# A gate scaling moved from VectorE to GpSimd in three feed-forward phases of a decoder trunk

**Profile.** How to read it: one execution, slowest core, us unless ns; L and a number is a source line. 1 busy time by engine, 2 the same in 40 slices (tenths; PEclk the granted TensorE clock), 3 DMA queues, 4 the chain that set the end, 5 groups by cost and what they waited for, 6 DMA issues and landing times.

```text
span 1924.4 us, 31064 instructions
## 1 busy us (share of the span) xinstructions
PE 1910.0 (99%) x12089; PEld 1681.9 (87%) x12089; DVE 1327.6 (69%) x1508; ACT 808.4 (42%) x1081; POOL 484.1 (25%) x377
## 2 busy tenths in 40 slices
PE   9999999999999999999999999999999999999998
PEld 8888888888877899998888999998887789999887
DVE  5544433368877799999436799996346599999723
ACT  5432222245355444445224444444235464444423
POOL 1312220011914044332010243331011015433100
PEclk9999999999999999999999999999999999999999
DMA  6243323335220333332344433323351133333321
GB/s 199 88 132 109 87 82 97 94 113 168 88 74 23 88 88 109 109 109 79 102 114 136 119 97 109 109 80 106 105 200 45 44 88 91 105 109 89 130 99 66
DMA packets 313983, 196.28 MB, mean 102 GB/s; under 512 B 18543, under 2 KB 304896, under 8 KB 313394
## 3 DMA queue, kind: packets, MB, share of 16 engines
q1 hardware_dynamic: 309872, 182.29, 32.9%
q10 hardware_dynamic: 3138, 9.79, 1.5%
q0 software_dynamic: 896, 3.16, 0.5%
HBM read 188.75 MB, written 6.46 MB: 101 GB/s over the span
## 4 chain that ended last, share of the span: by engine, by line
PE 85%; DVE 6%; POOL 3%; DMA 2%; issue 1%; ACT 1%; SPq 0%; DVEq 0%; ACTq 0%; POOLq 0%
PE ps L707 27%; PE ps L708 26%; PE ps L709 26%; POOL tri_tmp L3436 1%; POOL tri L3438 1%; DMA raw<-in_ffn_w_gate_up 1%; DVE w_lo L2310 1%; PE ps L1531 1%; DVE w_lo L2418 1%; PE ps L1505 1%; DVE rstd L2325 1%; DVE gate_up L2630 0%; DVE hid_lo L2647 0%; PE ps L1516 0%; PE ps L946 0%
## 5 line engine op out<-in xcount | busy, mean ns | idle before, releaser
L707 PE MATMUL ps<-x_hi,w_hi 128*128 128x256 f32 (+1 forms) x1790 | 596.4, 333 | 3.7 <-DVE w_lo L2425 1.9
L709 PE MATMUL ps<-x_hi,w_lo 128*128 128x256 f32 (+1 forms) x1790 | 586.8, 328 | 0.0
L708 PE MATMUL ps<-x_lo,w_hi 128*128 128x256 f32 (+1 forms) x1790 | 586.7, 328 | 0.0
L707 PEld LDWEIGHTS ps<-x_hi,w_hi 128*128 128x128 f32 x1790 | 340.5, 190 | 39.6 <-issue 3.8
L1596 ACT ACTIVATE w_hi<-raw 128x2048 fp32r<-128x2048 f32 (+2 forms) x116 | 192.9, 1663 | 429.0 <-PE ps L709 428.1
L2310 DVE TENSOR_TENSOR w_lo<-raw,w_hi 128x2048 fp32r<-128x2048 f32 (+2 forms) x115 | 249.4, 2168 | 174.0 <-ACT w_hi L1596 174.0
L709 PEld LDWEIGHTS ps<-x_hi,w_lo 128*128 128x128 f32 x1790 | 340.4, 190 | 29.9
L708 PEld LDWEIGHTS ps<-x_lo,w_hi 128*128 128x128 f32 x1790 | 340.7, 190 | 27.0 <-issue 0.5
L1666 ACT ACTIVATE w_hi<-sums 128x1024 fp32r<-128x1024 f32 (+1 forms) x129 | 135.9, 1054 | 210.1 <-POOL sums L3333 107.2
L707 PE MATMUL ps<-t_x,w_hi 128*128 128x256 f32 x768 | 218.4, 284 | 2.2 <-ACT rstd L1618 2.2
L708 PE MATMUL ps<-t_x,w_hi 128*128 128x256 f32 x768 | 217.3, 283 | 0.0
(11 more groups left out here) (385 smaller groups left out, 2835.8 us busy)
## 6 DMA issues: line engine op xcount, KB each, us to landing
raw<-in_ffn_w_gate_up SPq DMA_DIRECT2D x174, 512.0 KB, 5.0
raw<-in_ffn_w_down SPq DMA_DIRECT2D x48, 384.0 KB, 4.0
raw<-in_ffn_w_down SPq DMA_DIRECT2D x48, 320.0 KB, 3.3
raw<-in_gdn_w_in SPq DMA_DIRECT2D x26, 512.0 KB, 4.8
raw<-in_ffn_w_down SPq DMA_DIRECT2D x20, 512.0 KB, 4.3
raw<-in_w_out SPq DMA_DIRECT2D x16, 512.0 KB, 4.5
raw<-in_kv_w SPq DMA_DIRECT2D x12, 512.0 KB, 4.5
raw<-in_mem_w_kv SPq DMA_DIRECT2D x8, 512.0 KB, 4.1
```

The source lines that it names most:

```text
L707: nc.tensor.matmul(dst, hi, xh, start=first, stop=False)
L708: nc.tensor.matmul(dst, hi, xl, start=False, stop=False)
L709: return nc.tensor.matmul(dst, lo, xh, start=False, stop=last)
```

**Timings so far.**

| what | number |
|---|---|
| median time | 1924.68 us |
| the profiled execution's own time, and its span | 1926.22 us, 1924.4 us |
| busy over the span: TensorE, VectorE, ScalarE, GpSimd | 99%, 69%, 42%, 25% |
| granted TensorE clock | 1.00 |
| up1, 692 to 885 us (193 us): TensorE, VectorE, ScalarE, GpSimd busy | 192.03, 187.04, 88.65, 83.89 us |
| up2, the stretch 1120 to 1300 us (180 us): the same | 180.00, 170.79, 82.02, 69.51 us |
| chain that ended last, by engine: TensorE, VectorE, GpSimd | 85%, 6%, 3% |
| VectorE in up1, mean of one: cut of the sums L2425, partial sums L2605 and L2609 | 1396, 676 and 686 ns |
| VectorE in up1, mean of one: gate scaling L2630, gate sum L2624 | 905 and 687 ns |

**Computes.**

```python
def rmsnorm(x, gain):
    x32 = x.astype(jnp.float32)
    y = x32 * lax.rsqrt(jnp.mean(x32 * x32, axis=-1, keepdims=True) + EPS)
    return (y * gain.astype(jnp.float32)).astype(x.dtype)

def swiglu(x, w_gate_up, w_down):
    gate, up = jnp.split(x @ w_gate_up, 2, axis=-1)
    return (jax.nn.silu(gate) * up) @ w_down

h = h + 0.5 * swiglu(rmsnorm(h, ffn1_norm[l]), ffn1_w_gate_up[l], ffn1_w_down[l])
...
h = h + 0.5 * swiglu(rmsnorm(h, ffn2_norm[l]), ffn2_w_gate_up[l], ffn2_w_down[l])
```

**Patch.** The gate scaling leaves VectorE's order in all 66 units and enters GpSimd's, right ahead of the gate-times-up product of the same unit, with a new semaphore `gate_scaled`. SiLU on ScalarE waits for that semaphore. `gate_step` now counts three steps of VectorE per unit and no longer four. The core of the diff:

```diff
 def silu(n, j, i=0):
-    steps = 3 if n == 0 and normed else 0
-    act.wait_ge(gate_step, 4 * (NP * x + n + 1) + steps + 8 * i)
+    act.wait_ge(gate_scaled, NP * x + n + 1 + 2 * i)
     nc.scalar.activation(gate_up[:, j, 0, :], gate_up[:, j, 0, :],
                          ACT.Silu).then_inc(silu_ready, 1)
...
 # VectorE
-def gate_scale(n, j, i=0):
-    dve.wait_ge(evac, g + n + 1 + 2 * i)
-    nc.vector.tensor_tensor(gate_up[:, j, 0, :], gate_up[:, j, 0, :], rstd[:],
-                            ALU.mult).then_inc(gate_step, 1)
...
 def step(n, j, i=0, split=None):
     if n and not (n == 1 and normed):
         gates(n - 1, 1 - j, i)
-    if n > 1 and not (n == 2 and normed):
-        gate_scale(n - 1, 1 - j, i)
     if n:
         last_sums(n, i)
...
 # GpSimd
+def gate_scale(n, j, i=0):
+    if n == 0 and whole_first(name):
+        pool.wait_ge(rstd_ready, sums_before[fed_by[name]] + 1)
+    pool.wait_ge(evac, first_group[name] + n + 1 + 2 * i)
+    nc.gpsimd.tensor_tensor(gate_up[:, j, 0, :], gate_up[:, j, 0, :], rstd[:],
+                            ALU.mult).then_inc(gate_scaled, 1)
...
 def step(n, j, i=0):
     if n or fed_by[name] == "kv0":
         first_sum(u, n + 1, sums_used + n + 2, i)
     if n == 2:
+        gate_scale(0, 0)
         product(0, 0)
     if n > 1:
+        gate_scale(n - 1, 1 - j, i)
         after_second(n + 1, i)
         product(n - 1, 1 - j, i)
     after_direct(n + 1, i)
...
     step(NP - 2, 0)
+    gate_scale(NP - 2, 0)
     product(NP - 2, 0)
+    gate_scale(NP - 1, 1)
     product(NP - 1, 1)
```

More of the change, by code:

```diff
@@ L431, in build_trunk @@
         pair_hi_ready, pair_ready = sem("pair_hi_ready"), sem("pair_ready")
-        pool_sum, dve_sum = sem("pool_sum"), sem("dve_sum")
+        pool_sum, dve_sum, gate_scaled = sem("pool_sum"), sem("dve_sum"), sem("gate_scaled")
         direct_hi, direct_lo, sums_hi, sums_lo = (sem(n) for n in (
@@ L2594, in steps_before @@
                     def steps_before(n):
-                        return 4 * (NP * x + n) - (1 if n == 1 and normed else 0)
+                        return 3 * (NP * x + n)
                     def partial_sums(n, j, i=0):
@@ L2607, in partial_sums @@
                                                     gate_step, 4 if n == 1 and normed else 1)
-                        dve.wait_ge(gate_step, steps_before(n) + 1 + 8 * i)
+                        dve.wait_ge(gate_step, steps_before(n) + 1 + 6 * i)
                         nc.vector.tensor_tensor(two_halves(gate), over_heads(up[:, TOK:], 2),
@@ L2614, in up_second @@
                         dve.wait_ge(product_done, done + DONE * (n + 1) + 2 * DONE * i)
-                        dve.wait_ge(gate_step, steps_before(n) + 2 + 8 * i)
+                        dve.wait_ge(gate_step, steps_before(n) + 2 + 6 * i)
                         nc.vector.tensor_tensor(gate_up[:, j, 1, TOK:], gate_up[:, j, 0, TOK:],
@@ L2622, in gates @@
                         dve.wait_ge(unit_done, u + n + 1 + 2 * i)
-                        dve.wait_ge(gate_step, steps_before(n) + 3 + 8 * i)
+                        dve.wait_ge(gate_step, steps_before(n) + 3 + 6 * i)
                         nc.vector.tensor_tensor(gate, gate, over_heads(ps[:, bank_of(g + n) + 5, 0:TOK], 2),
                                                 ALU.add).then_inc(evac, 1)
-                    def gate_scale(n, j, i=0):
-                        dve.wait_ge(evac, g + n + 1 + 2 * i)
-                        nc.vector.tensor_tensor(gate_up[:, j, 0, :], gate_up[:, j, 0, :], rstd[:],
-                                                ALU.mult).then_inc(gate_step, 1)
                     def last_sums(n, i=0):
@@ L2678, in step @@
                             reciprocal_of_rms(fed_by[name], rstd[:])
-                            gate_scale(0, 0)
                         if n == 0:
@@ L2689, in step @@
                             next_direct(n, i)
[L2690 to L2693, removed]
                         if n == 0:
@@ L2713, in _ @@
                     gates(NP - 2, 0)
-                    gate_scale(NP - 2, 0)
                     last_sums(NP - 1)
@@ L2723, in _ @@
                     gates(NP - 1, 1)
-                    gate_scale(NP - 1, 1)
                     cut_lo(u + NP + 1)
```

**Predicted.** TensorE was taken to bound the phases at 10.08 us per unit; a loop of about 10.4 us without it would cost some 17 units in each of three phases 0.25 to 0.3 us, 13 us in all: 1937 us, range 1923 to 1955.

**Outcome.** Run time went up by 2.3%.

The kernel after takes 1969.55 us (median of 2 runs, 1969.44 to 1969.65) against 1924.68 us before: ratio 1.023, 95% interval 1.0214 to 1.0247, so 44.9 us are lost. The profiled execution took 1969.65 us, its span is 1967.9 us.

What follows compares the result with a forecast made beforehand.

Steps and rivals of the forecast that it cites:

- TensorE bounds these phases, VectorE's 0.83 us is off the path: Phases the change touches: matmuls gapless at 10.08 us per unit, so relieving VectorE wins at most a microsecond or so per phase start.
- A loop without TensorE closes through first sum, scaling, SiLU, rounding and cuts, at about 10.4 us: Each unit: GpSimd's scaling delays SiLU, ScalarE's rounding and VectorE's cuts, closing a loop of about 10.4 us against 10.08.
- The scaling takes 1.29 us like the product of the same shape: On GpSimd: scaling starts after the first sum ends at 781.72, takes about 1.29 us and ends near 783.1.
- About 10.4 us: Loop per unit: 1.30, 1.29, 0.64, 0.36, 1.49, 2.3, 1.36, 1.30 and some 0.35 us for hand-offs.
- The collision eats what VectorE was relieved of: On VectorE's cut of the sums: a collision with GpSimd's scaling costs up to 1.1 us, against 0.83 us relieved per unit.
- Some 17 units in each phase lose 0.25 to 0.3 us, 13 us in all: Three phases: slack lasts the first four or five units, then some 17 units each lose 0.25 to 0.3 us.
- The strongest way that was named to the other side: Smaller hand-offs and collisions keep the loop under 10.08 us; relieved VectorE shortens starts and ends of phases, for 1922 us.

**Why the prediction was right in the chain and wrong in the size.**

The main cause of the 44.9 us, shown by removing one half at a time: the scaling on GpSimd and VectorE's cuts and sums exclude each other, and SiLU, which waits for the scaling, stands ahead of the work that feeds TensorE. With a GpSimd multiplication of equal cost that nobody waits for, the kernel took 1941.20 us; with none, 1920.46 us; with the change, 1969.55 us. So the collisions cost 20.74 us, SiLU's wait (for the scaling, and for `rstd` at the start of a phase) another 28.35 us, and VectorE's relief gave back 5.06 us (1925.52 - 1920.46): 44.0 us. (The three add up by construction; what the runs show is the size of each. They were timed apart, beside kernels before of 1924.68, 1925.52 and 1925.43 us.) The split holds for this order of removal: SiLU's wait without the collisions was not run. In the middle of a phase the two act together: with the multiplication that nobody waits for, TensorE lost nothing there (busy 126.00 of 126.00 us from 712 to 838 us), and a chain with a scaling of 1.29 us would take some 9.6 us (an estimate: 10.61 less 0.99), under TensorE's 10.08.

Where the loss lies, by the distances of like matmuls on TensorE's timeline against the kernel before: some 7 us at the starts of the three phases, 17.5 us in their middle units, and 18 us in their last five units with the step to the next phase, 42.6 of the 44.9 us.

- **"TensorE bounds these phases, VectorE's 0.83 us is off the path": right.** With the scaling left out on both engines the kernel took 1920.46 us, 0.26% under the 1925.52 us of the kernel before, and VectorE stood idle 1.99 us per unit.
- **"A loop without TensorE closes through first sum, scaling, SiLU, rounding and cuts, at about 10.4 us": right in kind.** The unit went from 10.08 to 10.61 us, and the starts of these instructions add up to just that. With SiLU moved behind `take_first` and the rounding on ScalarE, and nothing else altered, the kernel took 1945.74 us.
- **"The scaling takes 1.29 us like the product of the same shape": this step failed.** Its median was 2.28 us, 2.31 us from its start to SiLU's. The product's 1.29 us had been read where GpSimd started just ahead of VectorE's cut and so had the first turn; it was VectorE's cut that then showed 2.82 us. The mean of that product over the whole kernel, 1676 ns on the page of before, already told that GpSimd waits elsewhere. In 55 of the 66 units the scaling starts right behind GpSimd's first sum (776.68 in the unit shown), some 0.4 us after VectorE has begun its next cut (776.32), so it comes second. The forecast counted a collision for VectorE alone, up to 1.1 us, and none for GpSimd.
- **"About 10.4 us": 0.2 us off only by luck, because two errors met.** The scaling was 1.0 us too short, and the other terms came to 9.1 us where their starts give 8.3 us, since durations and hand-offs were added although records overlap, and the cut was put at 2.3 us where it took 2.04. The loss per unit was 0.53 us and not 0.25 to 0.3; over the middle units that made 17.5 us, where 13 us had been forecast for the middle and last units together.
- **"The collision eats what VectorE was relieved of": too small.** Where VectorE waits for nothing and works off a lag behind TensorE, its unit takes 9.0 us without the scaling (first sums at 699.90 and 708.90), 9.6 us with it on VectorE (702.28 and 711.88) and 10.04 us with it on GpSimd and SiLU moved behind the rounding. The scaling costs VectorE 0.6 us when it does it itself and 1.04 us when GpSimd does.
- **"Some 17 units in each phase lose 0.25 to 0.3 us, 13 us in all": this step failed most.** It put the last five units at the rate of the others and the starts of the phases at nothing, or at a small gain; together these are some 25 us of the loss. Before, VectorE was faster than TensorE after a phase's start and built up a lead, which paid for the last units, 10.3 us each on VectorE (first sums at 851.51 and 861.82). With the change there is no lead, and the last units take 11.1 us (861.29 and 872.39), because ScalarE's rounding of `hid` for the next phase joins the chain there, between `take_first` and the rounding of the weights: 10.61 us, and the 0.52 us from its start to that of the next. TensorE also waits at the starts of the three phases, 3.2, 0.9 and 2.5 us, for `take_first`, which is queued behind the third unit's SiLU.

The strongest way that was named to the other side, a loop that stays under 10.08 us and 1922 us in all, is what the kernel does without any scaling (1920.46 us); with one on GpSimd it took 1969.55 us, and 1945.74 us with SiLU moved.

**What to carry to other kernels.**

Before moving an operation to an emptier engine, look at who queues behind its consumer: here ScalarE's SiLU had slack only as long as its input came from VectorE early. For VectorE and GpSimd count a collision on both sides, and read from the timeline which one starts first: here the operation ahead of the scaling on GpSimd ended just after VectorE had begun its next cut, in 55 of 66 units, and VectorE lost more (1.04 us per unit) than by doing the work itself (0.6 us). Look at the units with extra work apart: with SiLU moved, VectorE's 10.04 us per unit were enough in the middle of a phase, its 10.81 us in the last units were not, and some 16 of the 20 us that were still lost lay there. Freeing an engine that TensorE does not wait for is worth only its lead, here 5 us of 1925.

**What the runs showed of the hardware that was not expected.**

With one tile as both inputs, GpSimd's 128x512 multiplication was shorter than with two: 1.04 us at the least and 2.02 us in the middle, against 1.29 us (in the kernel after) and 2.28 us. A stand-in with other operands cost the kernel 4 us instead of 16, and would have hidden about a quarter of the loss (12 of 44.9 us).

Behind its longest wait TensorE also ran slower. Rows of the kernel after, TensorE's timeline from that wait on, and then TensorE's windows behind this wait and behind one of 2.50 us at the start of the third phase (us, busy us, granted clock, share of DMA, GB/s):

```profile
706.48 0.55 PE L707 MATMUL ps<-x_hi,w_hi 128*128 128x256 f32 x1 [3.22 <-ACT first_taken L1813]
706.83 0.42 PE L708 MATMUL ps<-x_lo,w_hi 128*128 128x256 f32 x1
...
709.83 0.31 PE L707 MATMUL ps<-t_x,w_hi 128*128 128x256 f32 x1
709.97 0.28 PE L708 MATMUL ps<-t_x,w_hi 128*128 128x256 f32 x1
```

```profile
706.48:709.83 3.35, 3.35 (x16) 0.50 0.17 41
1640.08:1643.20 3.12, 3.10 (x24) 1.00 0.18 45
```

Behind 3.22 us of waiting the matmuls start 0.21 us apart in place of 0.12, at a granted clock of 0.50, the lower of TensorE's two levels (1.2 GHz), and return to the upper (2.4 GHz) by 709.97: the 14 distances between the starts at 706.83 and 709.83 cost 14 x (0.214 - 0.12) = 1.3 us on top of the wait. Behind the 2.50 us the granted clock was 1.00. The waits of some 0.3 us at each unit did not lower it either: from 780 to 800 us it was 1.00.
